# Three lower parts of weight tiles on VectorE, the forget gates' chain by halves of the tokens, and memory's values transposed one piece sooner

## The chip, the core and the metric

The kernel runs as one program on one core of one Trainium2 chip. What counts is the time of one execution in microseconds (us), as the device measures it. The engines work side by side, each in its own program order, and wait for one another by semaphores: TensorE (PE, matmuls and transposes into eight PSUM banks), VectorE (DVE), ScalarE (ACT), GpSimd (POOL, which reaches only SBUF) and SyncE (SP), which issues all of the kernel's DMAs.

## The reference

One decoder layer on 1024 tokens of width 1024, in float32:

```python
h = rmsnorm(x, norm_w)
proj = h @ w_in      # q,k,v of 8 stick-breaking heads; q,k,v of 8 forgetting heads;
                     # 8 forget logits; q of 4 memory heads; the gate
log_f = log_sigmoid(f_logit + b_forget)           # (tokens, 8)
log_f_cum = cumsum(log_f over tokens)             # a bias of the forgetting heads' logits
m_k, m_v = split(rmsnorm(mem, mem_norm_w) @ w_mem_kv)   # mem: 256 x 1024
y = concat(stick_breaking(...), forgetting(..., log_f_cum), memory_attention(m_q, m_k, m_v))
y = per_head_rmsnorm(y) * silu(gate)
out = rmsnorm(x + y @ w_out, final_norm_w)
```

## The kernel before

**Two parts for every operand.** Every projection is done with two parts of each operand, an upper part (the value rounded to the type `fp32r`) and a lower part (the value less its upper part), and three matmuls: upper by upper, upper by lower, lower by upper. ScalarE makes upper parts, in `split_hi(n)` of weight tile n (line 1085, counted by semaphore `w_hi`). GpSimd makes the lower parts of all weight tiles, in `split_lo(n)` (line 1410, counted by `w_lo`). A weight tile is 128 x 1024 numbers, 512 KB. For the activations, ScalarE takes the upper and VectorE the lower part straight out of the PSUM bank of the transposes (`turned_hi`, `turned_lo`, lines 1243 and 1732).

**The opening.** TensorE first does warm-up matmuls (line 1033) on an identity. Meanwhile memory's two blocks of rows are squared (ScalarE one, VectorE the other), VectorE takes rsqrt (a chain of short instructions, lines 1541 on), and the rows are scaled: by VectorE with `scale` (line 1730; both halves of block 8 and the second half of block 9), by ScalarE with `scale_mem` (line 1236). Then four turns, `turn(0)` to `turn(3)`, each four transposes of 128 x 128, bring memory's columns into `memT`. After that TensorE works through the ten pieces of the list `FIRST`: 0 to 3 are memory's keys and values (weight tiles 0 to 3, lines 869 to 871), 4, 6, 7 and 9 its queries (tiles 4 and 5, lines 814 to 816), each for one half c of the 1024 tokens, 5 and 8 the forget logits of the two halves (lines 828 and 829). Piece 4 is a query piece of the first half, and piece 9 is the last query piece. `TURN_AT` places the turns of x (4 to 11 for tokens 0 to 511, 12 to 19 for the others) inside these pieces; they wait for the scaled rows by `x_scaled` (VectorE) and `x_scaled_act` (ScalarE). Matmuls of piece 4 wait for each turned column block as it comes. A piece is read out of its bank by `evacuate(q)` (upper parts by ScalarE, the rest by VectorE), counted in order by `piece_done`; a later piece waits for its bank by that count, piece 9 for the evacuation of piece 7.

**Memory's values.** They come out of pieces 2 and 3 with tokens in columns and have to be transposed: `MEM_VALUES_AT` names the steps (piece, part) after which TensorE does the two small transposes (line 902), here in piece 8. They share one bank, so the second waits for VectorE's finish of the first (`finish_small`, line 1617), which waits for ScalarE's `values_hi` (line 1133).

**The forget gates.** VectorE adds the bias (`f_u`), takes the absolute value for both halves at once (`forget_begin`, line 1750), and min(x, 0) with its sign turned (1751), and sets a row of ones (1752). ScalarE follows with an exponential (line 1335), and in tick `FORGET_TICK` = 2 with log(1 + e) (line 1353), for which it has to load another table of functions, and load the old one back (line 1355). VectorE adds (1756) and scans over the tokens (1757) in tick 3; SP stores the result in tick 5.

**The ticks.** The attention runs as 160 units of 128 queries, one a tick. The first 32 units are memory attention, ph 0 and 1. In a tick TensorE does the scores of one unit (lines 942 and 943), a few parts of projections for later phases out of a planned list, transposes of the probabilities (956) and values (975 and 976). Each unit's exponential is ScalarE's (1174), after VectorE's maximum (1692, 1693); scores of tick i wait for the exponential of tick i - 2. Transposed probabilities are split by ScalarE (`upper_part`, 1184) and VectorE (`lower_part`, 1698). The first transposes stand in tick 5, the first values in tick 6. In each tick ScalarE, VectorE, GpSimd and SP have their own orders; what a tick holds for an engine is done in the order of its loop's body.

**Output weights.** Five blocks of `w_out` are loaded, split and stored to device memory early, at the ticks in `W_OUT_AT`, pairs of (load, split); the store follows two ticks after the split. Loads 1 and 2 wait for the scan (their place is the chain's), 3 and 4 for the stored scan. SP issues everything in program order: a wait for one transfer holds all behind it. In the opening it loads memory's rows, tile 0, four small constants, tiles 1 and 2, rows of x, tile 3 and so on; `w_raw` and three row places are used again, so tile 4 waits for tile 0's lower part, rows 4 to 6 for the lower parts of tiles 1 to 3, tile 5 for that of tile 4.

Of the kernel before, what the change touches and what calls it, by code (L numbers as in the profile page):

```python
# [138 lines left out]
MEM_VALUES_AT = [(8, 1), (8, 7)]  # L139
WARM_UP = 30  # L140

FORGET_TICK = 2
# [170 lines left out]
W_OUT_AT = [(0, 4), (5, 8), (6, 10), (7, 12), (8, 14)]  # L313
# [27 lines left out]
def hybrid_layer(nc, x, mem, w_tiles, w_forget, w_out, norm_w, mem_norm_w, out_norm_w, b_forget,  # L341
# [7 lines left out]
    with ExitStack() as ctx:  # L349
# [159 lines left out]
        f_abs, f_exp, f_ln, f_scan, negL_out = sem("f_abs"), sem("f_exp"), sem("f_ln"), sem("f_scan"), sem("negL_out")  # L509
# [66 lines left out]
        def _(sp):  # L576
# [131 lines left out]
            load_tile(0)  # L708
            for dst, src in ((in_g, norm_w), (mem_g, mem_norm_w), (out_g, out_norm_w), (b_f, b_forget)):
                sp.dma_start(dst[:, :], src).then_inc(consts_in, 16)  # L710
            load_tile(1)
# [14 lines left out]
            for i in range(X0):  # L726
                if i == FORGET_TICK + 3:
                    sp.wait_ge(f_scan, 1)
                    sp.dma_start(negL_dram[:, :], f_m).then_inc(negL_out, 16)
# [71 lines left out]
        def _(pe):  # L801
# [198 lines left out]
            def turn(g):  # L1000
# [5 lines left out]
                if g == 0:  # L1006
                    pe.wait_ge(x_scaled, 1)
                    pe.wait_ge(x_scaled_act, 1)
                if g == MEM_TURNS // 2:
                    pe.wait_ge(x_scaled, 3)  # L1010
                if g == MEM_TURNS:
# [70 lines left out]
        def _(act):  # L1082
# [150 lines left out]
            def scale_mem():  # L1233

                row = mem_rows[1][:, 0:CW]
                act.activation(row, row, ACT.Copy, scale=rows3[:, 0, 1:2]).then_inc(x_scaled_act, 1)

            def scale(b):

                row = rows_in[b]  # L1240
                act.activation(row, row, ACT.Copy, scale=rows3[:, 0, b - 4:b - 3]).then_inc(x_scaled_act, 1)

# [55 lines left out]
            split_hi(2)  # L1298
            act.wait_ge(consts_in, 64)
            for g in range(MEM_TURNS):  # L1300
                turned_hi(g)
            split_hi(3)
# [9 lines left out]
            for g in range(MEM_TURNS, MEM_TURNS + KT):  # L1312
                turned_hi(g)
                if g == 7:
# [3 lines left out]
                                   ACT.Copy).then_inc(wf_hi, 1)  # L1318
                if g in (9, 11):
                    square({9: 4, 11: 6}[g])  # L1320
            split_next(1)
# [4 lines left out]
            for g in range(MEM_TURNS + KT, N_TURNS):  # L1326
                turned_hi(g)
                if g == MEM_TURNS + KT + 3:
                    evacuate(6)
            evacuate(7)  # L1330
            split_next(7)
            for n in range(len(MEM_VALUES_AT)):
                values_hi(n)
            act.wait_ge(f_abs, 1)
            act.activation(f_a, f_a, ACT.Exp, scale=-1.0).then_inc(f_exp, 1)
            for i in range(N_TICKS):
# [14 lines left out]
                if i == FORGET_TICK:  # L1351
                    act.wait_ge(f_exp, 1)
                    act.activation(f_a, f_a, ACT.Ln, bias=1.0).then_inc(f_ln, 1)

                    act.activation(x_sums[:, 0:1], ident[:, 0:1], ACT.Exp)
# [49 lines left out]
        def _(pool):  # L1405
# [72 lines left out]
            pool.wait_ge(x_r, 1)  # L1478
            for n in range(3):
                split_lo(n)  # L1480

            pool.wait_ge(x_ssq_dve, 2)
            split_lo(3)
            pool.wait_ge(x_r, 2)
            split_lo(4)
# [31 lines left out]
        def _(dve):  # L1517
# [208 lines left out]

            def scale(b, first, c0=0, c1=D):
# [20 lines left out]
            def forget_begin():  # L1748
                dve.wait_ge(piece_done, piece_of("F", 1, None) + 1)
                dve.scalar_tensor_tensor(out=f_a, in0=f_u, scalar=-1.0, in1=f_u, op0=ALU.mult, op1=ALU.max).then_inc(f_abs, 1)  # L1750
                link(dve.tensor_scalar(f_m, f_u, -1.0, 0.0, ALU.mult, ALU.max))
                link(dve.memset(f_one, 1.0))

            def forget_end():
                dve.wait_ge(f_ln, 1)
                link(dve.tensor_tensor(f_m, f_m, f_a, ALU.add))
# [50 lines left out]
            scale(8, 8, 0, CW)  # L1807
            scale(8, 8, CW, D)
            scale(9, 8, CW, D)
            dve.wait_ge(consts_in, 64)  # L1810
            for g in range(MEM_TURNS):
                turned_lo(g)
            square(1)
            dve.wait_ge(x_ssq, 4)
# [5 lines left out]
            for b in range(3):  # L1820
                scale(b, 0, 0, CW)
            scale(0, 0, CW, D)
            scale(1, 0, CW, D)
            evacuate(1)
            for g in range(MEM_TURNS, MEM_TURNS + KT):
                turned_lo(g)
                if g in (9, 11):
# [117 lines left out]
```

## Time and profile before

| | |
|---|---|
| median of 3 runs | 816.19 us (815.53 to 816.72) |
| the profiled execution | 815.31 us |
| its span (first to last instruction) | 813.6 us |
| TensorE busy | 796.4 us, 98% of the span, 4208 matmuls |
| VectorE busy | 586.9 us, 72% |
| ScalarE busy | 473.6 us, 58% |
| GpSimd busy | 253.4 us, 31% |

The page of the profile gives the busy time of each engine; matmuls are pipelined and their ends are modelled, so that a busy TensorE isn't TensorE at its peak. The chain of work that ended last, followed back from the end, is 90% TensorE, 3% each ScalarE, VectorE and DMA. Times in a timeline count from the start of the span.

### The profile page before, as it was taken

To read this page: it belongs to the slowest core of one execution; us is meant where nothing else is said; L and a number is where in the kernel's file an instruction comes from. 1 tells how busy PE (TensorE), PEld (TensorE's weight loads), DVE (VectorE), ACT (ScalarE), POOL (GpSimd) and SP (SyncE) were. 2 spreads that over 40 slices of the span, in tenths; PEclk is the share of its full clock that TensorE was granted. 3 is DMA by queue.
4 is the path that set the end of the run, shared out by engine and by line. 5 is a ranking of instruction groups with operands and counts; after the bars stand their busy time and mean duration, and the time that the engine had idled before them with its cause. 6 is when DMAs were issued, how large, how long until landed. Compare 5 with 4: busy or idle time off the path is not lost.

```text
span 813.6 us, 12188 instructions
## 1 busy us (share of the span) xinstructions
PE 796.4 (98%) x4208; PEld 672.7 (83%) x4208; DVE 586.9 (72%) x1199; ACT 473.6 (58%) x937; POOL 253.4 (31%) x382
## 2 busy tenths in 40 slices
PE   7999999999999999999999999999999999999996
PEld 7777777888888888888888888888888887888885
DVE  6977557567587977768797676879767677875575
ACT  6756686755756556674655577565456684542221
POOL 4312424233146323414642341454223111410000
PEclk9999999999999999999999999999999999999998
DMA  9313751202410421321043123104311398242532
GB/s 349 93 52 123 220 203 52 89 30 83 125 52 27 121 99 66 76 93 52 27 104 117 54 69 112 52 27 104 117 53 46 85 365 309 66 167 79 180 130 104
DMA packets 35277, 88.95 MB, mean 109 GB/s; under 512 B 3592, under 2 KB 11784, under 8 KB 34192
## 3 DMA queue, kind: packets, MB, share of 16 engines
q1 hardware_dynamic: 35216, 88.17, 32.8%
q8 instruction: 34, 0.56, 0.3%
q14 instruction: 27, 0.22, 0.1%
HBM read 57.72 MB, written 21.53 MB: 97 GB/s over the span
## 4 chain that ended last, share of the span: by engine, by line
PE 90%; ACT 3%; DVE 3%; DMA 3%; issue 1%; SPq 0%; POOL 0%; ACTq 0%; DVEq 0%
PE banks L814 16%; PE banks L816 15%; PE banks L815 15%; PE banks L855 11%; PE banks L956 8%; PE banks L976 5%; PE banks L943 4%; PE banks L942 4%; PE banks L975 4%; PE banks L996 2%; DMA work<-in_w_out 1%; PE banks L913 1%; PE banks L908 1%; DMA hT<-wo_dram 1%; PE banks L898 1%
## 5 line engine op out<-in xcount | busy, mean ns | idle before, releaser
L814 PE MATMUL banks<-hT,w_parts 128*128 128x512 f32 x576 | 237.9, 413 | 0.3 <-DVE hT L1738 0.3
L816 PE MATMUL banks<-hT,w_parts 128*128 128x512 f32 x576 | 226.0, 392 | 0.0
L815 PE MATMUL banks<-hT,w_parts 128*128 128x512 f32 x576 | 225.4, 391 | 0.0
L1698 DVE TENSOR_TENSOR pT<-banks,pT 128x512 fp32r<-128x512 f32 x208 | 109.0, 563 | 97.2 <-ACT pT L1184 95.9
L1184 ACT ACTIVATE pT<-banks 128x512 fp32r<-128x512 f32 x208 | 93.3, 498 | 131.5 <-PE banks L956 131.2
L816 PEld LDWEIGHTS banks<-hT,w_parts 128*128 128x128 f32 x576 | 108.1, 188 | 24.5
L814 PEld LDWEIGHTS banks<-hT,w_parts 128*128 128x128 f32 x576 | 108.6, 188 | 15.3 <-DVE fx_heads L1584 0.5
L1410 POOL TENSOR_TENSOR w_parts<-w_raw,w_parts 128x1024 fp32r<-128x1024 f32 x36 | 87.3, 2425 | 108.3 <-ACT w_parts L1085 98.5
L815 PEld LDWEIGHTS banks<-hT,w_parts 128*128 128x128 f32 x576 | 109.0, 189 | 13.0
L1658 DVE TENSOR_TENSOR_SCAN work<-work 128x639 f32<-128x639 f32 (+3 forms) x64 | 90.7, 1418 | 4.1 <-POOL work L1417 4.0
L1160 ACT ACTIVATE work<-banks 128x512 f32<-128x512 f32 (+2 forms) x96 | 47.7, 497 | 73.6 <-PE banks L943 56.8
L1417 POOL TENSOR_SCALAR_AFFINE_SELECT work<-work 128x128 f32<-128x128 f32 x64 | 30.8, 481 | 190.1 <-ACT work L1161 190.1
L956 PE MATMUL banks<-ident,work 128*128 128x128 f32 x640 | 88.4, 273 | 0.0
L956 PEld LDWEIGHTS banks<-ident,work 128*128 128x128 f32 x640 | 75.4, 140 | 11.1
L855 PE MATMUL banks<-hT,fx_heads 128*128 128x512 f32 x288 | 74.4, 396 | 0.8 <-DMA hT<-wo_dram 0.8
L855 PEld LDWEIGHTS banks<-hT,fx_heads 128*128 128x128 f32 x288 | 52.5, 188 | 11.2 <-DMA hT<-wo_dram 1.2
L1664 DVE TENSOR_TENSOR work<-work 128x639 f32<-128x639 f32 (+3 forms) x64 | 56.3, 880 | 6.9 <-DVE work L1658 0.5
L1177 ACT ACTIVATE work<-work,npeak 128x640 f32<-128x640 f32 (+3 forms) x64 | 49.6, 775 | 15.9 <-DVE npeak L1687 15.7
L1678 DVE CUSTOM_DVE_ANT_0 work<-banks,negL 128x512 f32<-128x512 f32 (+3 forms) x56 | 32.1, 574 | 25.5 <-PE banks L943 25.4
L1428 POOL TENSOR_SCALAR_AFFINE_SELECT diag<-negL 128x128 f32<-128x128 f32 x64 | 21.4, 342 | 92.6 <-DVE npeak L1687 92.5
L1161 ACT ACTIVATE work<-banks 128x512 f32<-128x512 f32 (+2 forms) x96 | 47.9, 498 | 0.0
L942 PE MATMUL banks<-sb_heads 128*128 128x256 f32 (+2 forms) x128 | 41.6, 325 | 3.5 <-ACT work L1174 3.5
(230 smaller groups left out, 1397.4 us busy)
## 6 DMA issues: line engine op xcount, KB each, us to landing
w_raw<-in_w_tiles SPq DMA_DIRECT2D x36, 512.0 KB, 4.0
hT<-wo_dram SPq DMA_DIRECT2D x14, 512.0 KB, 7.2
fx_heads<-fx_heads SPq DMA_DIRECT2D x8, 512.0 KB, 8.1
negL<-negL_dram SPq DMA_DIRECT2D x8, 512.0 KB, 6.8
yT_dram<-silu SPq DMA_DIRECT2D x8, 512.0 KB, 5.1
sb_heads<-sb_heads SPq DMA_DIRECT2D x8, 512.0 KB, 7.7
negL<-yT_dram SPq DMA_DIRECT2D x8, 512.0 KB, 4.9
work<-in_x SPq DMA_DIRECT2D x6, 512.0 KB, 7.8
```

The lines of the kernel that those rows point to most:

```text
L814: pe.matmul(o, w[0][:, k, :], hT[:, 0, k, tok], start=(k == 0), stop=False)
L815: pe.matmul(o, w[0][:, k, :], hT[:, 1, k, tok], start=False, stop=False)
L816: mm = pe.matmul(o, w[1][:, k, :], hT[:, 0, k, tok], start=False, stop=(k == KT - 1))
L855: mm = pe.matmul(banks[:, bank_of(q + c - p.c), :], yt, wo_part(j, r)[:, c, :], start=(j == order[0] and (l, r) == (0, 0)), stop=(j == ord ...
L942: pe.matmul(o, q, k[:, 0, c0:c1], start=True, stop=False)
L956: mm = pe.transpose(banks[:, T_BANK + n % 2, j * P:(j + 1) * P], p_row(u + j)[:, t.s * P:(t.s + 1) * P], ident[:, :])
L1177: act.activation(p_row(u), p_row(u), ACT.Exp, bias=top, accum_out=total).then_inc(fx_p, 1)
L1184: act.activation(pT[:, n % 3, 0, cols], banks[:, T_BANK + n % 2, cols], ACT.Copy).then_inc(t_hi, 1)
L1410: pool.tensor_tensor(w_part(n, 1), by_tiles(w_raw_of(n)), w_part(n, 0).bitcast(F32), ALU.subtract).then_inc(w_lo, 1)
L1658: dve.tensor_tensor_scan(left, left, left, 1.0, ALU.mult, ALU.bypass).then_inc(scanned, 1)
L1664: dve.tensor_tensor(b[:, 0:w - 1], b[:, 0:w - 1], f[:, 1:w], ALU.mult).then_inc(sb_p, 1)
L1698: dve.tensor_tensor(pT[:, n % 3, 1, cols], banks[:, T_BANK + n % 2, cols], pT[:, n % 3, 0, cols].bitcast(F32), ALU.subtract).then_inc(t_lo, 1)
```

## The change

Weight tiles 0, 3 and 4 get their lower parts from VectorE, with the same subtraction; GpSimd makes those of tiles 1 and 2, and 5 and later as before. Memory's second block is scaled with its halves exchanged between VectorE and ScalarE, and the first two turns wait for VectorE's two scalings alone. On ScalarE the upper part of tile 2 moves behind memory's turned rows and that of tile 5 forward, into turn 9. On VectorE the squares of rows 5 and 7 move behind turn 11, and the evacuations of pieces 1 and 3 move in among the turned rows. Memory's values are transposed within piece 7 and finished before piece 7's evacuation. The forget gates' absolute value and first exponential are done in two halves of the tokens; the logarithm, with its table loads, stands before the first tick; the sum is in tick 2, the scan in tick 4, the store in tick 5 as before. Of the output weights the third, fourth and fifth load move to ticks 5, 6 and 6. SP loads tile 1 before the four constants.

```diff
-MEM_VALUES_AT = [(8, 1), (8, 7)]
+MEM_VALUES_AT = [(7, 4), (7, 6)]
-FORGET_TICK = 2
+FORGET_SUM, FORGET_SCAN, FORGET_STORE = 2, 4, 5
-W_OUT_AT = [(0, 4), (5, 8), (6, 10), (7, 12), (8, 14)]
+W_OUT_AT = [(0, 4), (5, 8), (5, 10), (6, 12), (6, 14)]
 # SP
             load_tile(0)
+            load_tile(1)
             for dst, src in ((in_g, norm_w), (mem_g, mem_norm_w), (out_g, out_norm_w), (b_f, b_forget)):
...
-            load_tile(1)
 # TensorE, turn(g)
                 if g == 0:
-                    pe.wait_ge(x_scaled, 1)
-                    pe.wait_ge(x_scaled_act, 1)
+                    pe.wait_ge(x_scaled, 2)
                 if g == MEM_TURNS // 2:
                     pe.wait_ge(x_scaled, 3)
+                    pe.wait_ge(x_scaled_act, 1)
 # ScalarE
+            def forget_exp(c):
+                cols = slice(c * CW, (c + 1) * CW)
+                act.wait_ge(f_abs, c + 1)
+                act.activation(f_a[:, cols], f_a[:, cols], ACT.Exp, scale=-1.0).then_inc(f_exp, 1)
             scale_mem()
-            split_hi(2)
             act.wait_ge(consts_in, 64)
             for g in range(MEM_TURNS):
                 turned_hi(g)
+            split_hi(2)
             split_hi(3)
...
+                if g == 9:
+                    split_next(1)
                 if g in (9, 11):
                     square({9: 4, 11: 6}[g])
-            split_next(1)
...
+            for n in range(len(MEM_VALUES_AT)):
+                values_hi(n)
             evacuate(7)
             split_next(7)
-            for n in range(len(MEM_VALUES_AT)):
-                values_hi(n)
-            act.wait_ge(f_abs, 1)
-            act.activation(f_a, f_a, ACT.Exp, scale=-1.0).then_inc(f_exp, 1)
+            forget_exp(0)
+            forget_exp(1)
+            act.wait_ge(f_exp, 2)
+            act.activation(f_a, f_a, ACT.Ln, bias=1.0).then_inc(f_ln, 1)
+            act.activation(x_sums[:, 0:1], ident[:, 0:1], ACT.Exp)
 # GpSimd
-            pool.wait_ge(x_r, 1)
-            for n in range(3):
-                split_lo(n)
-            pool.wait_ge(x_ssq_dve, 2)
-            split_lo(3)
-            pool.wait_ge(x_r, 2)
-            split_lo(4)
+            pool.wait_ge(w_lo, 1)
+            split_lo(1)
+            split_lo(2)
 # VectorE
             scale(8, 8, 0, CW)
+            scale(9, 8, 0, CW)
             scale(8, 8, CW, D)
-            scale(9, 8, CW, D)
+            split_lo(0)
             dve.wait_ge(consts_in, 64)
             for g in range(MEM_TURNS):
                 turned_lo(g)
+            dve.wait_ge(w_lo, 3)
             square(1)
+            split_lo(3)
...
             for b in range(3):
                 scale(b, 0, 0, CW)
+            split_lo(4)
             scale(0, 0, CW, D)
             scale(1, 0, CW, D)
-            evacuate(1)
             for g in range(MEM_TURNS, MEM_TURNS + KT):
+                if g == MEM_TURNS + 4:
+                    evacuate(1)
                 turned_lo(g)
-                if g in (9, 11):
-                    square({9: 5, 11: 7}[g])
                 if g == 8:
                     evacuate(3)
+            square(5)
+            square(7)
...
-            evacuate(7)
             for n in range(len(MEM_VALUES_AT)):
                 finish_small(n)
+            link(dve.memset(f_one, 1.0))
+            forget_begin(0)
+            evacuate(7)
             evacuate(8)
-            forget_begin()
+            forget_begin(1)
...
-                if i == FORGET_TICK + 1:
-                    forget_end()
+                if i == FORGET_SUM:
+                    forget_sum()
+                if i == FORGET_SCAN:
+                    forget_scan()
```

## Rows read from the trace of the kernel before

**Rows 1.** Busy time by stretches: engine busy (instructions), granted clock, DMA share, GB/s.

```profile
200.00:300.00 100.00, 100.00 (x525) 84.88 (x524) 77.00 (x119) 60.83 (x122) 38.62 (x56) 1.00 0.32 95
12.00:14.50 2.50, 0.17 (x2) 0.00 (x0) 2.50 (x3) 1.41 (x4) 2.50 (x2) 1.00 1.02 419
...
800.00:813.60 13.60, 6.15 (x28) 4.75 (x26) 6.12 (x15) 2.17 (x5) 0.00 (x0) 0.85 0.36 140
```

**Rows 2.** Waits of TensorE, whole span: total us, times, longest us.

```profile
PE banks L942 <- ACT work L1174: 3.5, 3, 1.5
PE banks L1027 <- DVE yT L1730: 2.4, 1, 2.4
```

**Rows 3.** Timeline of TensorE, opening: start us, us, what [idle before <- releaser].

```profile
1.69 9.61 PE L1033 MATMUL banks<-ident 128*128 128x128 f32 x60 [1.69 <-POOL ident L1475]
...
17.89 0.35 PE L869 MATMUL banks<-fx_heads,w_parts 128*128 128x256 f32 x1
...
27.30 1.09 PE L1027 MATMUL banks<-ident,work 128*128 128x128 f32 x8 [0.55 <-DVE work L1730]
...
30.26 0.47 PE L814 MATMUL banks<-hT,w_parts 128*128 128x512 f32 x1 [0.29 <-DVE hT L1738]
```

**Rows 4.** Timeline of VectorE, opening.

```profile
9.04 3.00 DVE L1730 TENSOR_SCALAR negL<-negL,rows 128x512 f32<-128x512 f32 x2
...
14.44 3.36 DVE L1743 SCALAR_TENSOR_TENSOR fx_heads<-banks,mem_g,fx_heads 128x256 fp32r<-128x256 f32 x8
...
21.34 0.17 DVE L1543 TENSOR_SCALAR rows<-x_sums 128x4 f32<-128x4 f32 x1 [2.40 <-ACT pT L1226]
...
23.73 4.31 DVE L1730 TENSOR_SCALAR work<-work,rows 128x512 f32<-128x512 f32 x5
...
36.78 1.21 DVE L1724 CUSTOM_DVE_ANT_0 pT<-negL 128x1024 fp32r<-128x1024 f32 x1
```

**Rows 5.** Timeline of GpSimd, opening and first ticks.

```profile
9.09 2.67 POOL L1410 TENSOR_TENSOR w_parts<-w_raw,w_parts 128x1024 fp32r<-128x1024 f32 x1 [7.46 <-DVE rows L1536]
...
37.26 3.01 POOL L1410 TENSOR_TENSOR w_parts<-w_raw,w_parts 128x1024 fp32r<-128x1024 f32 x1 [5.71 <-ACT w_parts L1085]
...
69.57 2.39 POOL L1410 TENSOR_TENSOR w_parts<-work,w_parts 128x1024 fp32r<-128x1024 f32 x1 [8.57 <-ACT w_parts L1085]
```

**Rows 6.** Timeline of ScalarE, opening and first ticks.

```profile
15.27 0.47 ACT L1251 ACTIVATE fx_heads<-banks,mem_g 128x256 fp32r<-128x256 f32 x1 [1.86 <-PE banks L1027]
...
16.72 1.07 ACT L1085 ACTIVATE hT<-silu 128x1024 fp32r<-128x1024 f32 x1
...
70.10 1.28 ACT L1353 ACT_TABLE_LOAD   x1
...
100.03 1.06 ACT L1257 ACTIVATE fx_heads<-work 128x1024 fp32r<-128x1024 f32 x1 [3.18 <-DMA work<-in_w_out]
```

**Rows 7.** Instructions of VectorE: two lines' durations (ns min/median/max), three from the timeline.

```profile
L1712 DVE TENSOR_TENSOR fx_heads<-negL,fx_heads x8: 1209/1226/1227, 654.8 to 773.7; 128x1024 fp32r<-128x1024 f32 x8
...
L1730 DVE TENSOR_SCALAR work<-work,rows x7: 474/474/2726, 23.7 to 43.2; 128x512 f32<-128x512 f32 x5, 128x1024 f32<-128x1024 f32 x2
...
57.46 1.39 DVE L1584 SCALAR_TENSOR_TENSOR sb_heads<-banks,sb_heads 64x512 fp32r<-64x512 f32 x2 [2.33 <-ACT sb_heads L1120]
...
64.78 0.91 DVE L1752 MEMSET work<- 8x1024 f32 x1 [0.27 <-DVE work L1751]
...
73.73 2.28 DVE L1757 TENSOR_TENSOR_SCAN work<-work 8x1024 f32<-8x1024 f32 x1
```

**Rows 8.** Timeline of TensorE, last query piece and first ticks.

```profile
60.05 0.48 PE L814 MATMUL banks<-hT,w_parts 128*128 128x512 f32 x1
...
74.47 0.39 PE L942 MATMUL banks<-sb_heads 128*128 128x256 f32 x1 [1.54 <-ACT work L1174]
...
79.89 0.39 PE L975 MATMUL banks<-pT,sb_heads 128*128 128x512 f32 x1
...
101.69 0.35 PE L942 MATMUL banks<-sb_heads 128*128 128x256 f32 x1 [1.10 <-ACT work L1174]
```

More of the change, by code:

```diff
@@ L508, in hybrid_layer @@
         wf_hi, wf_lo = sem("wf_hi"), sem("wf_lo")
-        f_abs, f_exp, f_ln, f_scan, negL_out = sem("f_abs"), sem("f_exp"), sem("f_ln"), sem("f_scan"), sem("negL_out")
+        f_abs, f_exp, f_ln, f_sum, f_scan, negL_out = sem("f_abs"), sem("f_exp"), sem("f_ln"), sem("f_sum"), sem("f_scan"), sem("negL_out")
         negL_in = [sem("negL_in0"), sem("negL_in1")]
@@ L726, in _ @@
             for i in range(X0):
-                if i == FORGET_TICK + 3:
+                if i == FORGET_STORE:
                     sp.wait_ge(f_scan, 1)
@@ L1233, in scale_mem @@
             def scale_mem():
-                row = mem_rows[1][:, 0:CW]
+                row = mem_rows[1][:, CW:D]
                 act.activation(row, row, ACT.Copy, scale=rows3[:, 0, 1:2]).then_inc(x_scaled_act, 1)
@@ L1350, in _ @@
                     split_next(len(FIRST) - 1)
[L1351 to L1355, printed above, removed]
                 for j, (_, split) in enumerate(W_OUT_AT):
@@ L1725, in square, with split_lo @@
                                          op0=ALU.mult, op1=ALU.add, accum_out=x_sums[:, b:b + 1]).then_inc(x_ssq_dve, 1)
+            def split_lo(n):
+                dve.wait_ge(w_hi, n + 1)
+                dve.tensor_tensor(w_part(n, 1), by_tiles(w_raw_of(n)), w_part(n, 0).bitcast(F32), ALU.subtract).then_inc(w_lo, 1)
             def scale(b, first, c0=0, c1=D):
@@ L1746, in turned_lo, with forget_begin, forget_sum, forget_scan @@
                     ins.then_inc(xT_lo, 1)
[L1748 to L1754, printed above, removed]
+            def forget_begin(c):
+                u = f_u[:, c * CW:(c + 1) * CW]
+                dve.wait_ge(piece_done, piece_of("F", c, None) + 1)
+                dve.scalar_tensor_tensor(out=f_a[:, c * CW:(c + 1) * CW], in0=u, scalar=-1.0, in1=u, op0=ALU.mult,
+                                         op1=ALU.max).then_inc(f_abs, 1)
+                link(dve.tensor_scalar(f_m[:, c * CW:(c + 1) * CW], u, -1.0, 0.0, ALU.mult, ALU.max))
+            def forget_sum():
                 dve.wait_ge(f_ln, 1)
-                link(dve.tensor_tensor(f_m, f_m, f_a, ALU.add))
+                dve.tensor_tensor(f_m, f_m, f_a, ALU.add).then_inc(f_sum, 1)
+            def forget_scan():
+                dve.wait_ge(f_sum, 1)
                 dve.tensor_tensor_scan(f_m, f_one, f_m, 0.0, ALU.mult, ALU.add).then_inc(f_scan, 1)
```

## The prediction

> **What bounds the kernel now.** I read the stretches first. From 200 to 300 us TensorE is busy for all of 100 us at a granted clock of 1.00 [rows 1], and it is so from about 140 to 690 us: there nothing but less TensorE work could save time, and the change takes none away. So a gain can only come out of places where TensorE stood still, and it is kept if nothing after it runs by a clock of its own. The waits of TensorE name those places [rows 2]: 3.5 us for ScalarE's exponentials (three waits), 2.4 us for VectorE's scaling of the memory rows; two short ones stand in the timeline of the opening, 0.55 us at 27.30 and 0.29 us at 30.26 [rows 3]. A wait is counted from the modelled end of the last matmul; its successor could have started some 0.16 us sooner (it lasts 0.28, the pace is 0.12), which I add below.
>
> Then I asked why VectorE was late. Scaling half a row takes 0.47 us [rows 7], and undisturbed the next one starts some 0.40 behind it; but two of them took 3.00 at 9.04 us, and five took 4.31 at 23.73 [rows 4]. In both places GpSimd was making a lower part; at 9.09 it took 2.67 us, to 11.76, and VectorE's second scaling ends at 12.04, one scaling behind that [rows 4, 5]. Such a VectorE instruction stands still until GpSimd's is done. The other way round, GpSimd's 3.01 us at 37.26 are 0.6 more than its usual 2.40, and a VectorE instruction with two operands in SBUF ran from 36.78 to 37.99.
>
> **The change, part by part.**
>
> *Memory's rows and turns.* The first turn starts at 11.1 us as before: 60 warm-up matmuls hold TensorE until then [rows 3]. The three scalings, with GpSimd waiting, end at about 9.04 + 0.40 + 0.40 + 0.47 = 10.3, so turns 2 and 3 follow at once and the 2.4 us wait goes. VectorE's first lower part (128x1024, 1.23 us by a like instruction [rows 7]) ends at 11.5, hidden under the turns. What is late next is ScalarE's upper part, 0.36 us an instruction (four from 15.27 to 16.72 [rows 6]), and then VectorE's eight lower parts, 3.36 us [rows 4]: they start after turn 0 and its two upper parts, at 12.75, and end at 16.1 instead of 17.80. TensorE's last quarter of the first piece goes from 17.89 [rows 3] to 16.2: **1.69 us**.
>
> *Scaling the first four rows.* VectorE now waits for GpSimd's third part: ScalarE's upper parts of the turns end at 14.75, upper part 2 (1.07) at 15.8, GpSimd's 2.40 at 18.3. Behind that wait in VectorE's queue stand a square (1.21, pace 1.14), lower part 3 (1.23) and the rsqrt chain (23.73 - 21.34 = 2.4 before [rows 4]): 19.5, 20.7, 23.1. ScalarE's squares end near 20.3, 1.0 sooner, no later than this. Then three scalings without GpSimd: 24.4. TensorE reaches turn 4 at 26.58 - 1.69 = 24.9, so it doesn't wait, and the 0.55 + 0.16 also goes: turn 4 gains 2.41. This has 0.5 us of cover; beyond, each microsecond that part 2 is late is a microsecond of TensorE. Lower part 4 and two scalings end by 26.3, turned row 4's lower part by 27.0, and TensorE needs it at 27.4: the 0.29 + 0.15 at 30.26 goes too, **0.72 + 0.44 more, 2.85 in all**.
>
> *The first query piece.* VectorE's evacuation of piece 1 (1.4) now stands inside the turned rows, and on ScalarE upper part 5 (1.06) and a square stand ahead of turned rows 10 and 11. I get lower part 10 at 33.6 where TensorE wants it at 33.4, and 11 about 0.1 late: **-0.25**, between 0 and -1.0 (that one ScalarE instruction uncovered).
>
> *Memory's values two pieces sooner.* Transpose 1 needs VectorE's finish of transpose 0, which now stands behind the last turned row: about **-0.2**. Ahead of evacuation 7 VectorE has the second finish (0.4), a memset (0.91) and two forget instructions on 512 columns (0.69 as half of [rows 7]'s 1.23 plus its fixed part, 0.47). Before, it had idled 2.33 us there [rows 7] and finished 1.2 us ahead of the last query piece (58.85 to 60.05 [rows 8]); now it finishes near 57.95 where TensorE is ready at 57.55: **-0.4**, between 0 and -1.0. The last query piece thus starts near 58.05, 2.0 sooner.
>
> *The forget gates.* In tick 2 ScalarE loads a table (1.28 us from 70.10 [rows 6]), takes the logarithm and loads the old table again; TensorE's scores at 74.47 had waited 1.54 + 0.16 for it [rows 8]. Now this stands ahead of the ticks, behind evacuation 8 and its absolute value (60.1); with the exponential of 512 columns (0.6), two loads, the logarithm (1.06 as for any 1024 columns [rows 6]) and a last 0.2 it ends near 64.65, just when exponential 0 can start (scores 0 at 63.6, 1.15 us to the exponential as before). Queued behind it are that exponential, an evacuation and a weight split; the scores of tick 3 have 1.0 us of cover. **+1.70.** In exchange the scan (2.28 [rows 7]) moves from a tick in which TensorE stood still to tick 4, ahead of the evacuation of the keys (1.39, as two such halves take [rows 7]), the maximum of tick 5 (0.6) and the first lower part (0.7) on VectorE. The sum ahead of it (1.21) falls on GpSimd's weight part of 69.57 [rows 5], 2.1 sooner. If it starts beside it, the lower part ends 0.75 us after TensorE wants it for the values at 79.89 [rows 8]; if it waits for GpSimd's end, 1.24 after. GpSimd's 3.01 us is the nearest row, so I take **-1.24** (ends 0 and -2.4, a whole GpSimd instruction in the way).
>
> The Trainium skill, in SBUF — State Buffer, section "SBUF: two separate sides", says that VectorE and GpSimd share a port pair, held by one of them for a whole instruction, and that two operands in SBUF count against a GpSimd instruction that reads SBUF. By it the sum waits; the row at 37.26 agrees with 0.6 us. By it the lower parts on VectorE would also cost GpSimd time if they met, and without it the total below would be 0.5 better.
>
> *Output weights.* Three loads move from ticks 6, 7, 8 to 5, 6, 6, on SP's queue ahead of the tile load and key copies of tick 7, which wait for GpSimd anyway. The last one had landed at 100.0, with ScalarE idle for 3.18 us [rows 6] and TensorE for 1.10 + 0.17 at 101.69 [rows 8]. It is issued about 10 us sooner now, and the upper part is ready: **+1.27**; a later wait of 0.2 us for a lower part I leave as it is. On SP the loads also pass the first store, which costs nothing that TensorE awaits there. Tile 1's load ahead of four small ones only brings upper part 1 forward, off the path.
>
> Sum: 1.69 + 0.72 + 0.44 - 0.25 - 0.2 - 0.4 + 1.70 - 1.24 + 1.27 = 3.73 us. The profiled execution took 815.31 (span 813.60 and 1.71 around it); it would take 811.6. The median of the runs shown is 816.19, 0.88 above it; the same gain from there gives **812.4**.
>
> **The rivals.**
> *A: no new wait appears.* With -0.25, -0.2, -0.4 and -1.24 at nothing the gain is 5.8: 810.4. For it speaks that each is under 1.3 us beside idle time on VectorE that I place by hand; against it, that the queue ahead of the values is counted from whole rows.
> *B: a port meeting on the path.* The forget instruction of 0.47 us is of the kind that stood still at 9.04. GpSimd's part of tile 6 starts by my times 0.3 to 0.6 us after it. If it starts first, evacuation 7 comes 2.4 us later, past its 0.4, and the last query piece 2.4 to 2.8 later: the gain is 0.9 to 1.3, 815.1; where the wait at the first values (1.24) then falls away, since TensorE comes there later, it is 2.3, 813.9.
> *C: the change doesn't do what it says:* the exponential waits for the logarithm at the new place by all of the old 1.7, and the loads still come late (1.27): gain 0.8, 815.4. Against: 1.0 us of cover, and ten on the loads.
> *D, slower: the clock.* Where TensorE now waits row by row (13 to 16 us), the granted clock falls from 2.4 to 1.2 GHz. For it: at the end, with pauses, it is 0.85 [rows 1]. Against: in the gap of 12.0 to 14.5 it stayed 1.00 [rows 1]. The projections' matmuls, 0.118 apart, would take twice as long; from 3.73 / 0.118 = 32 of the 96 matmuls the gain is gone, and all 96 make it 11.3 - 3.7 = 7.6 slower: 823.8.
>
> **How the numbers follow.** My forecast 0.62, with a range of its own of 811.0 to 813.8; A 0.18, B 0.11, C 0.05, D 0.04. The range for 8 in 10 leaves out D, C and most of B's first case, and the far end of A: 810.0 to 814.6. About 0.2% (1.6 us) is what a measurement of this kernel tells from no change: the forecast, A and half of B are faster by more, 0.86; the rest of B and C are the same, 0.10; D slower, 0.04.
>
> **What would show it.** Right: the turns run on without a pause at 12 us; turn 4 starts near 24.9; TensorE's wait for the logarithm and the one at 101.69 are gone; a new one of about 1 us stands at the first values. Wrong: turn 4 later than 25.5 (GpSimd's part 2 is the path); the last query piece later than 58.5 (B); the wait for ScalarE back in the first four ticks (C); a granted clock under 1.00 before 30 us (D). The prediction fails as a whole if the gain at tick 16 isn't seen at the end.

## The result and the profile after

The changed kernel takes 809.61 us (median of 4 runs, 808.99 to 810.13), the kernel before on the same chip 815.86 (4 runs, 815.41 to 816.72): a ratio of 0.9923, interval 0.9911 to 0.9935. The gain of 6.25 us has the sign that was forecast and 1.7 times the size: 3.73 were forecast, and 809.61 lies 0.39 us under the low end of the range. The profiled execution took 808.99 us (815.31 before), its span is 807.3 us (813.6).

The busy time of each engine, from the page of the kernel after:

```profile
PE 795.2 (99%) x4208; PEld 671.4 (83%) x4208; DVE 583.8 (72%) x1204; ACT 473.8 (59%) x938; POOL 245.1 (30%) x379
```

TensorE has the same 4208 matmuls and is busy for nearly as long as before (795.2 us, 796.4 before); most of what went is waiting. All of its waits, after (total us, times, longest us), against [rows 2]:

```profile
PE banks L1033 <- POOL ident L1480: 1.7, 1, 1.7
PE banks L942 <- ACT work L1174: 1.1, 2, 0.9
PE banks L869 <- DVE fx_heads L1747: 0.8, 1, 0.8
PE banks L975 <- DVE pT L1698: 0.5, 2, 0.3
PE banks L855 <- DMA hT<-wo_dram: 0.3, 1, 0.3
PE banks L814 <- DVE sb_heads L1584: 0.2, 1, 0.2
```

The 2.4 us for VectorE's scaling are gone, and of the 3.5 us for ScalarE 1.1 are left; the longest of them, 0.9 at 117 us, was there before (at 123). New, as foreseen, are a short one before memory's first piece (0.8), one before the last query piece (0.2) and, at the scores of tick 6 and the first values, two of 0.21 and 0.29 us where the prediction named one of about 1 us.

The timeline of TensorE after, at the places of [rows 3] and [rows 8]:

```profile
1.68 8.36 PE L1033 MATMUL banks<-ident 128*128 128x128 f32 x60 [1.68 <-POOL ident L1480]
9.94 0.33 PE L1027 MATMUL banks<-ident,negL 128*128 128x128 f32 x1
...
14.98 0.35 PE L869 MATMUL banks<-fx_heads,w_parts 128*128 128x256 f32 x1
...
23.68 1.03 PE L1027 MATMUL banks<-ident,work 128*128 128x128 f32 x8
...
26.35 0.47 PE L814 MATMUL banks<-hT,w_parts 128*128 128x512 f32 x1
...
56.75 0.50 PE L814 MATMUL banks<-hT,w_parts 128*128 128x512 f32 x1 [0.19 <-DVE sb_heads L1584]
...
69.48 0.28 PE L942 MATMUL banks<-sb_heads 128*128 128x256 f32 x1
...
75.72 0.47 PE L975 MATMUL banks<-pT,sb_heads 128*128 128x512 f32 x1 [0.29 <-DVE pT L1698]
...
98.39 0.28 PE L942 MATMUL banks<-sb_heads 128*128 128x256 f32 x1
```

Each row less its counterpart of before is the gain up to there, and the steps of that gain stand beside the terms of the sum. Three starts of before that no row ahead shows are from the same timeline: 11.14 for the first turn, 98.35 and 104.33 for the scores of ticks 15 and 17 (94.26 and 98.39 after). The wait of 1.10 us at 101.69 in [rows 8] is at tick 16, between the two.

| up to | before | after | gain so far | step | forecast |
|---|---|---|---|---|---|
| first turn | 11.14 | 9.94 | 1.20 | 1.20 | 0 |
| last quarter of piece 0 | 17.89 | 14.98 | 2.91 | 1.71 | 1.69 |
| turn 4 | 27.30 | 23.68 | 3.62 | 0.71 | 0.72 |
| piece 4 | 30.26 | 26.35 | 3.91 | 0.29 | 0.44 |
| last query piece | 60.05 | 56.75 | 3.30 | -0.61 | -0.85 |
| scores of tick 4 | 74.47 | 69.48 | 4.99 | 1.69 | 1.70 |
| scores of tick 15 | 98.35 | 94.26 | 4.09 | -0.90 | -1.24 |
| scores of tick 17 | 104.33 | 98.39 | 5.94 | 1.85 | 1.27 |
| end of the span | 813.6 | 807.3 | 6.3 | 0.36 | 0 |

The steps that were worked out from waits came out within 0.02 us in three places, and nearly all of the miss is in four others: the first turn, the ticks from 4 to 15, ticks 15 to 17, and the end.

VectorE after, opening and forget chain, against [rows 4] and [rows 7]:

```profile
9.00 0.49 DVE L1734 TENSOR_SCALAR negL<-negL,rows 128x512 f32<-128x512 f32 x1
9.41 0.48 DVE L1734 TENSOR_SCALAR yT<-yT,rows 128x512 f32<-128x512 f32 x1
9.80 0.48 DVE L1734 TENSOR_SCALAR negL<-negL,rows 128x512 f32<-128x512 f32 x1
...
54.86 0.41 DVE L1757 TENSOR_SCALAR work<-work 8x512 f32<-8x512 f32 x1
...
67.10 2.65 DVE L1761 TENSOR_TENSOR work<-work 8x1024 f32<-8x1024 f32 x1
...
70.71 2.27 DVE L1765 TENSOR_TENSOR_SCAN work<-work 8x1024 f32<-8x1024 f32 x1
```

GpSimd after, its parts for tiles 6 and 7 and its next product, against [rows 5]:

```profile
55.25 2.38 POOL L1415 TENSOR_TENSOR w_parts<-w_raw,w_parts 128x1024 fp32r<-128x1024 f32 x1 [22.79 <-ACT w_parts L1085]
66.28 2.39 POOL L1415 TENSOR_TENSOR w_parts<-work,w_parts 128x1024 fp32r<-128x1024 f32 x1 [8.65 <-ACT w_parts L1085]
71.90 3.27 POOL L1451 TENSOR_TENSOR silu<-silu,negL 128x1024 fp32r<-128x1024 f32 x1 [3.22 <-ACT negL L1262]
```

The three scalings run 0.4 us apart, without GpSimd. The sum met GpSimd's part and took 2.65 us; it ends some 1.1 us behind that part, as if it had started there. And rival B's condition wasn't met: the forget instruction began at 54.86, 0.39 us ahead of GpSimd's part (55.25), and took no longer than it does alone.

### The profile page after: what moved, and what is told of

Read it like the earlier page. It is cut to its first block, busy times and chain, and to the rows that moved or that the text cites. A ratio compares the mean times of both kernels' runs of the same rounds, so it can differ in the third digit from the quotient of the medians.

```text
span 807.3 us, 12191 instructions
## 1 busy us (share of the span) xinstructions
PE 795.2 (99%) x4208; PEld 671.4 (83%) x4208; DVE 583.8 (72%) x1204; ACT 473.8 (59%) x938; POOL 245.1 (30%) x379
## 4 chain that ended last, share of the span: by engine, by line
PE 93%; DVE 3%; ACT 2%; DMA 1%; issue 1%; SPq 0%; POOL 0%; POOLq 0%; ACTq 0%; DVEq 0%
PE banks L814 16%; PE banks L816 15%; PE banks L815 15%; PE banks L855 11%; PE banks L956 8%; PE banks L976 5%; PE banks L943 5%; PE banks L975 4%; PE banks L942 4%; PE banks L996 2%; PE banks L913 1%; PE banks L1033 1%; PE banks L908 1%; DMA hT<-wo_dram 1%; PE banks L1027 1%; PE banks L898 1%
## 5 line engine op out<-in xcount | busy, mean ns | idle before, releaser
L1415 POOL TENSOR_TENSOR w_parts<-w_raw,w_parts 128x1024 fp32r<-128x1024 f32 x34 | 81.5, 2398 | 98.5 <-ACT w_parts L1085 98.5
L956 PEld LDWEIGHTS banks<-ident,work 128*128 128x128 f32 x640 | 75.4, 140 | 11.1
```

The costliest lines, as they stand in the source:

```text
L956: mm = pe.transpose(banks[:, T_BANK + n % 2, j * P:(j + 1) * P], p_row(u + j)[:, t.s * P:(t.s + 1) * P], ident[:, :])
L1415: pool.tensor_tensor(w_part(n, 1), by_tiles(w_raw_of(n)), w_part(n, 0).bitcast(F32), ALU.subtract).then_inc(w_lo, 1)
```

## The experiments

Four kernels ran on a second chip (kernel before 816.50 us there), four on a third (815.84), four on a fourth (816.58). Ratios are to the kernel before on the same chip.

**Why the first turn is earlier: the warm-up.** Theory W: it starts when the later of two is done, the warm-up or VectorE's second scaling, and the warm-up's length differs from run to run. Rival: something in the change itself pulls the turn forward.

*The changed kernel again, twice.*

> The changed kernel, unchanged, a second profile. Theory W: its first turn starts when the 60 warm-up matmuls end, and that end moves from execution to execution with the moment at which their pace doubles (7.5 us in the profile of before, 4.7 in that of after); the 1.20 us by which turn 0 came sooner in the profile of after than I forecast are that, not the change. Then turn 0 starts anywhere from 9.9 to 11.1 us here, turn 4 follows it one for one (23.7 to 24.9), and the times lie from 809.0 to 810.2. Rival V: the early first turn belongs to the change; turn 0 is at 9.9 and turn 4 at 23.7 again, whatever the pace.

> The changed kernel itself once more, beside the three below on one chip, so that they are compared with it and not with the kernel before. All theories: 0.991 to 0.994 of the kernel before (5 to 7 us faster). Theory W says besides that its first turn starts at the later of two ends, the warm-up's and VectorE's second scaling, between 9.9 and 11.1 us, and that the starts of the eight query pieces follow it by a constant 13.7 us (23.68 less 9.94 in its first profile).

810.20 us, ratio 0.9915 (0.9882 to 0.9947), and 810.60, ratio 0.9924 (0.9907 to 0.9941). In the first, VectorE could start on memory's rows at 5.91 us instead of 5.28, and the first turn waited for VectorE to 10.58. Its times, 810.05 to 812.18, lie mostly above the 809.0 to 810.2 that were expected. The highest is the profiled execution, which shows a granted clock of 0.95 in every stretch, the one from 200 to 300 us too, though as many matmuls ran there as in [rows 1] (524 and 525); why is open, and nothing below rests on it. In the second, TensorE's timeline reads:

```profile
1.69 9.83 PE L1033 MATMUL banks<-ident 128*128 128x128 f32 x60 [1.69 <-POOL ident L1480]
...
11.36 0.27 PE L1027 MATMUL banks<-ident,negL 128*128 128x128 f32 x1
...
25.04 1.04 PE L1027 MATMUL banks<-ident,work 128*128 128x128 f32 x8
```

The same 60 matmuls took 9.83 us, not 8.36, and turn 4 came 13.68 us behind the first turn (13.74 in the first profile; 13.67 to 13.96 in all profiles of this opening): what the first turn loses or wins is passed on. The first turn's start, 11.36, is just outside the expected 9.9 to 11.1. What differs is the pace of the warm-up. Weight loads of the warm-up from 4.7 to 7.7 us (busy and instructions, granted clock, DMA share, GB/s), first in the first profile of the changed kernel, then in this run:

```profile
4.70:7.70 3.00, 3.00 (x29) 1.00 1.03 354
```

```profile
4.70:7.70 3.00, 3.00 (x16) 1.00 0.99 333
```

They start at 0.21 us each and go on at 0.107, and the change from the one to the other came at about 4.7 us in the one run and 7.7 in the other (7.5 in the profile before). The column of the clock prints 1.00 throughout, but 0.21 is the pace at the lower level, 1.2 GHz, as a run below shows. The Trainium skill says in "TensorE: Matmul & The Clock Gate", part 1 (the HAM clock gate), that the number of slow matmuls at the start differs between runs of one kernel; these runs agree, with 1.47 us between two of them.

*More and fewer warm-up matmuls* (each pass of the loop is two), in the changed kernel (40 and 24) and in the kernel before (40):

```diff
-WARM_UP = 30
+WARM_UP = 40
```

> The changed kernel with 80 warm-up matmuls. W: 20 more at 0.107 us end 2.1 us later, and nothing behind them has cover: turn 0 at 11.8 to 13.2 us, median 811.2 to 811.8. V (the warm-up doesn't bound the opening): 809.6.

> The kernel before with 80 warm-up matmuls. W: no change, 815.9 within 0.3: turns 0 and 1 come 2.1 us later but still end before turn 2's wait for VectorE's last scaling (14.58 us), which covers up to some 2.5 us. So the kernel before couldn't show when its warm-up ended and the changed one can. If the warm-up bounds the kernel before too: 818.0.

> The changed kernel with 48 warm-up matmuls in place of 60. W: they end by 8.4 to 9.8 us in either case, the first turn waits for VectorE's second scaling (9.9 us) in every execution, and the times come together at 808.8 to 809.3, 0.3 to 0.8 below the median of after (809.61). V: no difference, 809.6. A third way, that fewer warm-up matmuls leave TensorE at the lower of its two paces in the first pieces: 128x256 matmuls at 0.24 instead of 0.12 us there, 5 us or more slower.

Changed kernel with 40: 812.23 us, ratio 0.9938 (0.9916 to 0.9961), 2.0 us over the changed kernel on that chip, as W says, though above the 811.2 to 811.8 that were expected. Kernel before with 40: 815.76, ratio 0.9982 (0.9965 to 0.9999), so no loss. TensorE's timeline, first in the changed kernel, then in the kernel before:

```profile
13.09 0.27 PE L1027 MATMUL banks<-ident,negL 128*128 128x128 f32 x1
```

```profile
14.95 0.33 PE L1027 MATMUL banks<-ident,negL 128*128 128x128 f32 x1 [0.92 <-DVE yT L1730]
```

With 40 the changed kernel's first turn starts at 13.09 and turn 4 at 26.76, 13.67 behind it. In the kernel before, the first turn starts at 13.00, which only uses up part of the wait for VectorE (0.92 in place of 2.40). So the warm-up was hidden before and is on the path after: W holds, and the forecast's "as before" held a term that the change had uncovered. Changed kernel with 24: 809.74, ratio 0.9902 (0.9865 to 0.9938). Its first turn did wait for VectorE (0.99 us, to 10.44), but the 808.8 to 809.3 that were expected didn't come, and that it is faster than with 30 isn't shown: the ranges of the two overlap.

**What the opening is worth without any VectorE lower part.** In the kernel before, only GpSimd's waits are moved:

```diff
-            pool.wait_ge(x_r, 1)
+            pool.wait_ge(x_scaled, 3)
...
-            pool.wait_ge(x_r, 2)
+            pool.wait_ge(x_scaled, 8)
```

> The kernel before, where GpSimd begins its first lower part only after VectorE's three scalings of memory's rows, and its fifth only after VectorE's five scalings of x; GpSimd still makes all lower parts. Theory P, what counts is that the two engines don't meet, not who makes the parts: the scalings take 0.4 to 0.5 us each, the waits at 14.58 and 27.30 go, the last quarter of piece 0 starts near 16.2 and piece 4 near 27.4, and 2.6 to 3.2 us are gained. Rival M, GpSimd's 2.4 us a part are then late for the first and the fifth tile: TensorE waits for a lower part, gain under 1.0.

812.74 us, ratio 0.9962 (0.9949 to 0.9976): 3.1 us, half of the whole gain, for two waits. By the traces it is 2.2 us, at piece 4 (28.02 for 30.26) as at the end of the span (811.4 for 813.6); the other 0.9 these two executions don't show. VectorE's timeline, the same instructions as in [rows 4], and TensorE's:

```profile
9.16 0.88 DVE L1730 TENSOR_SCALAR negL<-negL,rows 128x512 f32<-128x512 f32 x2
...
23.43 2.07 DVE L1730 TENSOR_SCALAR work<-work,rows 128x512 f32<-128x512 f32 x5
```

```profile
10.76 0.30 PE L1027 MATMUL banks<-ident,negL 128*128 128x128 f32 x1 [0.31 <-ACT yT L1236]
...
24.77 1.09 PE L1027 MATMUL banks<-ident,work 128*128 128x128 f32 x8 [0.16 <-DVE work L1730]
...
28.02 0.50 PE L814 MATMUL banks<-hT,w_parts 128*128 128x512 f32 x1 [0.57 <-POOL w_parts L1410]
```

Two scalings take 0.88 us instead of 3.00, five 2.07 instead of 4.31: GpSimd's parts were what held them. What the lower parts on VectorE add is the last line: here GpSimd's part of tile 4 is late for piece 4 by 0.57 us (rival M, in part), and after the change it isn't.

**The output weights.** The new ticks alone in the kernel before, and the old ones in the changed kernel:

```diff
-W_OUT_AT = [(0, 4), (5, 8), (6, 10), (7, 12), (8, 14)]
+W_OUT_AT = [(0, 4), (5, 8), (5, 10), (6, 12), (6, 14)]
```

> The kernel before with only the output weights' loads at the new ticks (5, 5, 6, 6). T: the same 1.6 to 2.0 us faster than before, since nothing else has to do with it; the wait at the scores of tick 16 (1.10) is gone. Forecast's term 1.27. If the gain needs the earlier forget chain (two loads wait for the scan): under 0.7.

> The changed kernel with the output weights' loads at their old ticks (5, 6, 7, 8). Theory T, from the two traces: the scores of tick 17 stand 5.94 us ahead of before in the changed kernel and those of tick 15 only 4.10, so the loads are worth 1.84 us, both waits of before (for the exponential and for the lower part behind it): 1.6 to 2.0 us slower than the changed kernel, some 4.4 faster than before. My forecast's term: 1.27. If the loads were not the cause of ScalarE's 3.18 us: no difference.

New ticks in the kernel before: 814.10 us, ratio 0.9980 (0.9972 to 0.9989), a gain of 1.7 us, and neither of the two waits of before (1.10 and 0.21) is left in its trace. Old ticks in the changed kernel: 812.42, ratio 0.9960 (0.9947 to 0.9972). ScalarE and TensorE there:

```profile
96.78 1.06 ACT L1262 ACTIVATE fx_heads<-work 128x1024 fp32r<-128x1024 f32 x1 [3.36 <-DMA work<-in_w_out]
```

```profile
98.44 0.36 PE L942 MATMUL banks<-sb_heads 128*128 128x256 f32 x1 [1.27 <-ACT work L1174]
...
100.51 0.50 PE L975 MATMUL banks<-pT,sb_heads 128*128 128x512 f32 x1 [0.23 <-DVE pT L1698]
...
101.08 0.28 PE L942 MATMUL banks<-sb_heads 128*128 128x256 f32 x1
```

From the scores of tick 15 (94.94) to those of tick 17 it takes 6.14 us, after the change 4.13: 2.01. The second wait, 0.23 us for a lower part, stands one tick behind the first, and goes with it: an exponential that is late makes the probabilities' parts of the next values late too. By the ratios the old ticks cost 3.0 us; the changed kernel didn't run on that chip, and the intervals of the two ratios allow 2.0 as well.

The kernel with the new ticks showed one thing more, in an opening that the edit doesn't touch. There all three of VectorE's scalings waited for a GpSimd part, and not two as in the profile before (the first two took 5.19 us and not 3.00), and TensorE stood still for 3.88 us. VectorE and GpSimd, then TensorE, then TensorE in the stretch behind it (busy, granted clock, DMA share, GB/s), and last the same view of the changed kernel's first profile:

```profile
9.20 5.19 DVE L1730 TENSOR_SCALAR negL<-negL,rows 128x512 f32<-128x512 f32 x2
...
9.25 2.36 POOL L1410 TENSOR_TENSOR w_parts<-w_raw,w_parts 128x1024 fp32r<-128x1024 f32 x1 [7.62 <-DVE rows L1536]
```

```profile
16.93 0.33 PE L1027 MATMUL banks<-ident,negL 128*128 128x128 f32 x1 [3.88 <-DVE yT L1730]
...
17.64 0.42 PE L1027 MATMUL banks<-ident,yT 128*128 128x128 f32 x1
17.85 0.42 PE L1027 MATMUL banks<-ident,negL 128*128 128x128 f32 x1
```

```profile
18.20:20.80 2.60, 2.60 (x14) 0.50 1.03 411
```

```profile
12.00:24.00 12.00, 11.31 (x93) 1.00 0.90 354
```

The granted clock fell to 0.50, 1.2 GHz, from about 17.4 to 20.7 us, and 128-column transposes stand 0.21 us apart, the slow pace of the warm-up. So what rival D feared happens in an execution with the old opening. In the first profile of the changed kernel, which has no such wait, the clock stayed at 1.00 from 12 to 24 us.

**The forget chain.** Theory S: the 0.9 us lost before the first values come from the sum's meeting with GpSimd's part of tile 7. Rival: from the place of the scan.

*Sum and scan one tick sooner.*

```diff
-FORGET_SUM, FORGET_SCAN, FORGET_STORE = 2, 4, 5
+FORGET_SUM, FORGET_SCAN, FORGET_STORE = 1, 3, 5
```

> The changed kernel with the forget gates' sum in tick 1 and the scan in tick 3 in place of 2 and 4. Theory S: in the changed kernel the sum takes 2.65 us in place of 1.21, since it starts beside GpSimd's lower part of tile 7, and the scan then stands ahead of the first lower part; the new waits at the scores of tick 6 (0.21) and the first values (0.29) cost 0.87 by the shift of the two traces. Here the sum is done before GpSimd starts: it takes 1.21, both waits go, 0.5 to 0.9 us faster than the changed kernel. Rival: the scan in tick 3 holds up the maximum of tick 4 by as much, no difference.

810.69 us, ratio 0.9937 (0.9924 to 0.9949), where the changed kernel has ratios of 0.9915 to 0.9924 on three other chips: nothing gained. VectorE and TensorE:

```profile
67.28 3.17 DVE L1761 TENSOR_TENSOR work<-work 8x1024 f32<-8x1024 f32 x1
```

```profile
71.75 0.39 PE L942 MATMUL banks<-sb_heads 128*128 128x256 f32 x1 [1.40 <-ACT work L1174]
...
77.16 0.40 PE L975 MATMUL banks<-pT,sb_heads 128*128 128x512 f32 x1
```

The expectation failed because the meeting stayed: in tick 1 the sum stands behind the evacuation of the last query piece, which ends at 67.25, and GpSimd had begun at 66.99. It now held the maximum of tick 2, and TensorE waited 1.40 us at tick 4.

*Sum in tick 0, scan in tick 3* (`0, 3, 5` in that line), and the same with 24 warm-up passes.

> The changed kernel with the sum of the forget chain in VectorE's tick 0 and the scan in tick 3 (2 and 4 there). In the run with the sum in tick 1 the sum still began 0.3 us after GpSimd's lower part (67.28 against 66.99) and took 3.17 us. Theory S (the 0.88 us lost before the first values of an sb unit are the sum's meeting with GpSimd's part of tile 7): here the sum runs at about 63.4 us, three us before that part, takes 1.2 us, the wait of 0.21 us at tick 6 is gone, and values(0) start 12.5 to 13.0 us after scores(0) (13.40 in the changed kernel): 0.4 to 0.9 us faster than the changed kernel. Rival (the 0.88 us are the scan's place, or GpSimd's product that the scan holds up): values(0) stay 13.3 us or more after scores(0), and the time within 0.3 us of the changed kernel's.

> The same with 24 warm-up matmuls for 30. Theories W and S together: the first turn waits for VectorE's second scaling, the granted clock of the opening stays at 1.00, 0.1 to 0.6 us less from the warm-up and 0.4 to 0.9 us from the sum: 0.5 to 1.5 us faster than the changed kernel. If S is wrong only 0.1 to 0.6 us remain; if fewer warm-up matmuls leave the clock at its lower level, the turns of memory run at 0.21 us each in place of 0.11 and it is not faster.

808.77 us, ratio 0.9904 (0.9886 to 0.9922), and 808.53, ratio 0.9899 (0.9880 to 0.9917), where the changed kernel took 810.60 on that chip. The two don't differ by more than their spread. VectorE and TensorE of the first, and the first turn of the second:

```profile
64.10 1.20 DVE L1761 TENSOR_TENSOR work<-work 8x1024 f32<-8x1024 f32 x1
...
69.57 2.27 DVE L1765 TENSOR_TENSOR_SCAN work<-work 8x1024 f32<-8x1024 f32 x1
```

```profile
70.22 0.28 PE L942 MATMUL banks<-sb_heads 128*128 128x256 f32 x1
...
75.53 0.39 PE L975 MATMUL banks<-pT,sb_heads 128*128 128x512 f32 x1
```

```profile
10.42 0.33 PE L1027 MATMUL banks<-ident,negL 128*128 128x128 f32 x1 [1.69 <-DVE yT L1734]
```

The sum is alone, and the values start without a wait, 12.47 us behind the scores of tick 0 (63.06), where the changed kernel needs 13.40: 0.93 us. The medians give more than was expected, 1.8 us for 0.4 to 0.9 (and 2.1 for 0.5 to 1.5 in the second kernel); the other 0.9 isn't explained by this place, and the first turn, at 10.99 here, starts at another time in each execution. But this edit moved the sum and the scan, so by itself it doesn't tell S from its rival. The next run does.

*The logarithm back in tick 2, the sum in tick 3, the scan in tick 4.*

```diff
-            act.wait_ge(f_exp, 2)
-            act.activation(f_a, f_a, ACT.Ln, bias=1.0).then_inc(f_ln, 1)
-            act.activation(x_sums[:, 0:1], ident[:, 0:1], ACT.Exp)
...
+                if i == 2:
+                    act.wait_ge(f_exp, 2)
+                    act.activation(f_a, f_a, ACT.Ln, bias=1.0).then_inc(f_ln, 1)
+                    act.activation(x_sums[:, 0:1], ident[:, 0:1], ACT.Exp)
```

> The changed kernel with ScalarE's logarithm put back into tick 2 (behind evacuation and upper part of the last query piece) and the sum in tick 3, the scan in tick 4. Theory L (the 1.70 us won at tick 4 are the logarithm out of tick 2, and the 0.88 us lost by tick 6 the sum's meeting): TensorE waits 1.3 to 1.7 us for ScalarE at tick 4 again, the sum no longer meets GpSimd's part and takes 1.2 us, and the net is 0.6 to 1.0 us slower than the changed kernel. Rival (the gain at tick 4 comes from the weights or the evacuations ahead of the ticks): no wait at tick 4 and the time within 0.3 us of the changed kernel's. If the sum's meeting is not what costs the 0.88 us: 1.5 to 1.9 us slower.

811.89 us, ratio 0.9941 (0.9923 to 0.9959), 1.29 over the changed kernel. VectorE and TensorE:

```profile
69.75 1.21 DVE L1762 TENSOR_TENSOR work<-work 8x1024 f32<-8x1024 f32 x1 [0.29 <-ACT work L1359]
...
72.81 2.27 DVE L1766 TENSOR_TENSOR_SCAN work<-work 8x1024 f32<-8x1024 f32 x1
```

```profile
71.74 0.38 PE L942 MATMUL banks<-sb_heads 128*128 128x256 f32 x1 [1.54 <-ACT work L1174]
...
77.77 0.47 PE L975 MATMUL banks<-pT,sb_heads 128*128 128x512 f32 x1 [0.46 <-DVE pT L1699]
```

The wait for the logarithm is back to the hundredth (1.54 as in [rows 8]). The sum meets nothing, and yet the values are late: they start 2.69 us behind the scan's end (75.08), as they start 2.74 behind it in the changed kernel (72.98). Between lie, on VectorE, the keys' evacuation, the maximum and the first lower part. So with the scan in tick 4 its end sets the first values, whether or not the sum met GpSimd: the rival, not S. My expectation for this kernel, 0.6 to 1.0, was S's and too small; 1.29 lies between it and the 1.5 to 1.9 that I gave for a wrong S. From the scores of tick 4 to the first values it takes:

| | sum alone | sum beside GpSimd's part |
|---|---|---|
| scan in tick 3 | 5.42 (kernel before), 5.31 (sum in tick 0) | 5.41 (sum in tick 1) |
| scan in tick 4 | 6.03 (logarithm in tick 2) | 6.24 (changed kernel) |

So the place of the scan costs 0.6 to 0.8 us, and the meeting another 0.2 where the scan is in tick 4. (With the sum in tick 1 the meeting costs too, but earlier, as the wait of 1.40 us at tick 4.) The sum's extra 1.44 us in the changed kernel moved the scan only by about 0.2: the maximum of tick 4 stands ahead of the scan, and ran at 70.19 where by the lag of tick 0 (62.82 less 62.32) it could have run at 69.98.

## Why the prediction was right or wrong

**The opening.** Memory's turns, turn 4 and piece 4 were worked out from the wait for GpSimd, and the run with the moved waits shows that mechanism by itself. Piece 4 gained its wait, 0.29, and not the 0.15 that the forecast added to it. The step that failed is "The first turn starts at 11.1 us as before: 60 warm-up matmuls hold TensorE until then". I took a duration of one execution for a property of the kernel. Before, its variation vanished in the wait to 14.58; after, it goes into the time, and it was 1.20 us in the profiled run. In the profiled execution this is nearly half of the miss of 2.6 us, and my range held no term for it. In the medians its share isn't measured and is likely smaller: in six other profiles of this opening, with the same 60 matmuls, the first turn started between 10.39 and 11.36, on average at 10.85, which would be a gain of 0.3; the one with 11.36 had no gain here at all, and took 811.14.

The kernel before has a scatter of its own that my baseline left out. Of its 41 executions on the three other chips, 20 have a mean granted clock of 0.995 or less, and their median is 816.94 us (up to 821.20); that of the other 21 is 815.73. The profile with the standstill of 3.88 us belongs to the first kind (0.995), the profile of before that I worked from to the second (815.31, 0.997), and 45 of the 46 executions of the changed kernel and its variants on these chips are at 0.997 or above. So a part of the gain in the medians is probably this loss, which the changed opening no longer has. The other executions of the first kind were not profiled, so this isn't shown.

**The query pieces and memory's values** cost 0.61, with 0.85 forecast (-0.25, -0.2 and -0.4 together). None of the three was tried alone.

**The logarithm** is right in place and size: 1.70 forecast, 1.69 seen, and its wait returned when it was put back.

**The first values:** -0.90 for -1.24. The scan's place was right, and the price of the sum's meeting with GpSimd was not. Of the two ends that the text worked out, 0.75 without a wait for GpSimd's end and 1.24 with it, the sum did wait: it took 2.65 us for 1.21. By the Trainium skill, SBUF — State Buffer, "SBUF: two separate sides", it would; the trace agrees, and here GpSimd's part kept its 2.39. The failed step is that this delay would be handed on in full, 0.49 us: the table above has 0.2. VectorE had idle time ahead of the maximum of tick 4, and most of the delay went there. In the other direction the scan held GpSimd's product, which took 3.27 us from 71.90; no wait of TensorE for it is shown.

**The output weights:** 1.85 for 1.27. Up to the scores of tick 16 (101.69 before, 96.33 after) it is 1.27, as forecast; the other 0.58 is from there to tick 17. The failed step is "a later wait of 0.2 us for a lower part I leave as it is". That wait was the echo of the first: it went with it when the new ticks stood alone, and came back with it when the old ones did. These 0.58 us alone are more than the 0.39 by which the range was missed.

**The end:** 0.36 us that I didn't forecast. A wait for a DMA at 673 us (line 855) is 0.3 us here and was 0.8 before; in the other profiles of the changed kernel and its variants it is between 0.0 and 1.2 (1.2 in the one that took 811.14). What sets it is open, so these 0.36 us are one execution's and no effect of the change that is shown.

**The rivals.** A was nearest in time (810.4) but not in mechanism: its four costs were there, 1.51 us together. B stayed out: in all ten profiles of this opening the forget instruction began 0.38 to 0.40 us ahead of GpSimd's part. C didn't occur, nor did D in the first profile of the changed kernel. The 816.19 us that the forecast started from is also 0.33 us above the kernel before as it ran beside the changed one.

## What to carry to other kernels

Removing a wait uncovers what had been finishing under it: list everything that ends inside the wait, and ask for each how much it varies between executions. A late engine can charge twice, once at the wait and once more when its late product reaches the next consumer, so look for an echo behind each wait: here tick 16 had one, and the logarithm's wait at tick 4 had none (the values at 79.89 in [rows 8] start without a wait). And before a delay is passed down a queue, look for the instruction in that queue that waits for somebody else: it absorbs the delay, and moving the work ahead of it or away (the scan to tick 3, the sum to tick 0) can be a cheap edit, here worth 0.93 us by the traces and 1.8 by the medians.

## What the runs showed of the hardware

The same warm-up of 60 matmuls took 8.36 to 9.83 us, because TensorE went from 0.21 to 0.107 us a matmul at about 4.7 us in one execution and 7.7 in another, while the clock column read 1.00 in both. After a standstill of 3.88 us TensorE resumed, and half a microsecond later the granted clock fell to 0.50 for some 3.3 us; after one of 2.40 us [rows 2] it stayed at 1.00. And a VectorE instruction can wait for one GpSimd part after another: two half-row scalings took 0.88 us alone, 3.00 with one GpSimd part in the way and 5.19 with two. Between the last two the recorded starts don't tell: in both, the first scaling is recorded 0.05 us ahead of GpSimd's part (9.04 and 9.09 in [rows 4] and [rows 5], 9.20 and 9.25 with the new ticks); it took 0.49 us in the one and waited for the whole part in the other.
